# Recent cached values stored from SBUF, latents expanded in three fp32r passes, and the work of the latent pages moved forward

**Profile.** How to read it: one execution, slowest core, us unless ns; L and a number is a source line. 1 busy time by engine, 2 the same in 40 slices (tenths; PEclk the granted TensorE clock), 3 DMA queues, 4 the chain that set the end, 5 groups by cost and what they waited for, 6 DMA issues and landing times.

```text
span 332.0 us, 4484 instructions; the slowest of 8 cores (329.4 to 332.0 us)
## 1 busy us (share of the span) xinstructions
PE 304.3 (92%) x1766; PEld 216.8 (65%) x1766; DVE 219.1 (66%) x252; ACT 210.4 (63%) x304; POOL 43.2 (13%) x54
## 2 busy tenths in 40 slices
PE   0899999999999999789879988899999999999992
PEld 0688899888888344589666846555556668555550
DVE  0660349961568725723676769687998897996774
ACT  2656589432786664736874575869587667984471
POOL 0000140000013345313354301000000000000000
PEclk9999999999999999959999999999999999999998
DMA  6999995899898999999966776799999999999101
GB/s 155 327 319 288 288 318 210 177 147 246 221 320 239 155 172 271 226 251 269 296 220 233 256 244 231 224 351 317 322 354 320 339 341 337 346 335 342 67 0 34
DMA packets 14805, 83.88 MB, mean 253 GB/s; under 512 B 2487, under 2 KB 2500, under 8 KB 7232
## 3 DMA queue, kind: packets, MB, share of 16 engines
q1 hardware_dynamic: 12528, 78.14, 77.2%
q0 software_dynamic: 1968, 5.16, 6.1%
q10 hardware_dynamic: 288, 0.28, 0.7%
HBM read 82.95 MB, written 9.01 MB: 277 GB/s over the span
## 4 chain that ended last, share of the span: by engine, by line
PE 65%; DVE 12%; ACT 7%; DMA 7%; SPq 5%; issue 4%; DVEq 0%; ACTq 0%
PE ps L803 16%; PE ps L805 15%; PE ps L804 15%; DMA ring<-in_wst 7%; PE ps L934 4%; PE ps L793 3%; DVE ringLo L1334 3%; PE ps L1035 2%; PE ps L1037 2%; PE ps L1036 2%; ACT ringHi L486 2%; ACT moreHi L486 1%; SPq L415 1%; SPq L412 1%; PE ps L902 1%
## 5 line engine op out<-in xcount | busy, mean ns | idle before, releaser
L1334 DVE TENSOR_TENSOR ringLo<-ring,ringHi 128x2048 fp32r<-128x2048 f32 (+2 forms) x27 | 58.2, 2158 | 23.5 <-ACT ringHi L486 23.5
L803 PE MATMUL ps<-ringHi,xHi 128*128 128x512 f32 (+2 forms) x144 | 52.8, 367 | 10.8 <-DVE ringLo L1363 9.7
L486 ACT ACTIVATE ringHi<-ring 128x2048 fp32r<-128x2048 f32 (+2 forms) x27 | 48.7, 1808 | 15.3 <-PE ps L805 10.2
L804 PE MATMUL ps<-ringHi,xLo 128*128 128x512 f32 (+2 forms) x144 | 52.4, 364 | 0.0
L805 PE MATMUL ps<-ringLo,xHi 128*128 128x512 f32 (+2 forms) x144 | 52.2, 363 | 0.0
L803 PEld LDWEIGHTS ps<-ringHi,xHi 128*128 128x128 f32 x144 | 27.7, 192 | 15.3 <-DVE ringLo L1363 9.7
L805 PEld LDWEIGHTS ps<-ringLo,xHi 128*128 128x128 f32 x144 | 27.7, 192 | 4.0
L804 PEld LDWEIGHTS ps<-ringHi,xLo 128*128 128x128 f32 x144 | 27.7, 192 | 3.9
L1334 DVE TENSOR_TENSOR ringLo<-ring,moreHi 128x2048 fp32r<-128x2048 f32 x12 | 27.4, 2286 | 3.3 <-ACT moreHi L486 3.3
L805 PE MATMUL ps<-ringLo,fHi 128*68 128x512 f32 (+1 forms) x68 | 25.9, 380 | 0.0
L1334 DVE TENSOR_TENSOR moreLo<-more,ringHi 128x2048 fp32r<-128x2048 f32 x10 | 22.6, 2286 | 4.1 <-ACT ringHi L486 4.1
(11 more groups left out here) (324 smaller groups left out, 612.9 us busy)
## 6 DMA issues: line engine op xcount, KB each, us to landing
ring<-in_wst SPq DMA_DIRECT2D x34, 1024.0 KB, 9.7
more<-in_wst SPq DMA_DIRECT2D x14, 1024.0 KB, 9.0
out_o_ck<-in_ck SPq DMA_DIRECT2D x4, 1022.0 KB, 18.4
out_o_cv<-in_cv SPq DMA_DIRECT2D x4, 1022.0 KB, 20.8
ring<-in_wst SPq DMA_DIRECT2D x5, 768.0 KB, 7.0
xt<-in_xtok SPq DMA_DIRECT2D x4, 512.0 KB, 20.4
xRaw<-in_xT SPq DMA_DIRECT2D x3, 640.0 KB, 13.2
ring<-in_wst SPq DMA_DIRECT2D x2, 896.0 KB, 7.2
```

What stands on the lines that cost most here:

```text
L486: act.activation(high(name, 0, n), raw(name, 0, n), ACT.Copy).then_inc(w_hi, 1)
L803: mm(out, hi, wpart(name, 0, c0, n), start=first, stop=False)
L804: mm(out, lo, wpart(name, 0, c0, n), start=False, stop=False)
L1334: v.tensor_tensor(low(name, 0, n), raw(name, 0, n), high(name, 0, n).bitcast(F32), ALU.subtract).then_inc(w_lo, 1)
```

**Starting point.**

| | us |
|---|---|
| time, median of 3 runs | 333.58 (332.96 to 333.62) |
| the profiled execution's own time | 333.77 |
| its span, slowest core | 332.0 (cores 329.4 to 332.0) |
| PE, DVE, ACT, POOL busy | 304.3, 219.1, 210.4, 43.2 |

**Task.**

```python
def decompress(latent, lw):
    kv = (latent @ lw['w_kvb']).reshape(*latent.shape[:-1], H_A, NOPE_DIM + V_DIM)
    return rmsnorm(kv[..., :NOPE_DIM], lw['g_kn']), kv[..., NOPE_DIM:]
# mla_prompt: k_nope, v = decompress(latent of the 512 prompt tokens), causal attention
# mla_sample, per sample: lat = cached latent pages (16 pages of 128 rows x 256) + 4 new rows,
#   k_nope, v = decompress(lat), attention of the 4 new queries over 2052 keys
# dilated_sample, per sample:
    K = jnp.concatenate([k_buf, k_new], axis=1)      # 2048 cached rows of 512 + 4 new ones
    V = jnp.concatenate([v_buf, v_new], axis=1)
    ... attention over rows picked by (window, dilation) = (128,1), (512,4), (2048,16)
    return merged, K[:, -2048:], V[:, -2048:]        # the updated window buffers
```

**Patch.**

- The last 512 rows of the cached values are in SBUF anyway (pieces cv0 and cv1). They are stored from there to the output by GpSimd's queue, and the four DRAM-to-DRAM copies of cached values are shortened from 2044 to 1532 rows in all. The slots of cv0 and cv1 are free only after these stores.
- The prompt's latents are split into hi and lo, and va and kn are computed in three fp32r passes. The piece wkv (1024 KB, fp32) becomes wvt (512 KB, split into hi and lo); the key part takes the split copy that the pages already use.
- The latent pages 0 to 7 (pt0) come earlier in the ring, in the slot that cr0 frees, with other gates; their hi and lo are made earlier. The first halves of pages 0, 1 and 2 are computed before the page loop, between the window steps.
- Of the three copies issued behind wkt one remains there; the two others are issued behind g0_0 and u0_0, at the start of the feed-forward weights.
- Hi and lo of pt1, wo2 and wo3 are made in halves at other page steps, and some steps of ScalarE and VectorE are reordered.

The diff, with context and smaller parts left out:

```diff
@@ -66,8 +66,8 @@
 PIECES += [(f"qb{i}", 2 * QL, True) for i in range(3)]
-PIECES += [("wkv", 2048, False)] + [(f"ck{i}", 2 * NW * P, False) for i in range(2)] + [("wkt", 1024, False)]
-PIECES += [(f"pt{i}", 2048, True) for i in range(2)]
+PIECES += [("pt0", 2048, True), ("wvt", 1024, True)] + [(f"ck{i}", 2 * NW * P, False) for i in range(2)] + [("wkt", 1024, False)]
+PIECES += [("pt1", 2048, True)]
...
@@ -77,11 +77,13 @@
-GATES = {"pt0": (None, "kT3", "va0", "va1", "va2", "va3", "kn0", "kn1"), "pt1": ("ex2", "S2", "kn2", "kn3", "qx", "qA1", "sw0", "sw1"),
+GATES = {"pt0": (None, "kT1", "kT3", "qb1", "va0", "va1", "va2", "va3"), "pt1": ("ex2", "S2", "kn2", "kn3", "qx", "qA1", "sw0", "sw1"),
-COPIES = {"qs0": 3, "wkt": 3, "cv0": 1, "cv1": 1}
+COPIES = {"qs0": 3, "wkt": 1, "cv0": 1, "cv1": 1, "g0_0": 1, "u0_0": 1}
 WEIGHTS = [n for n, _, split in PIECES if split]
+WEIGHTS.remove("wvt")
+WEIGHTS.insert(WEIGHTS.index("pt0"), "wvt")
...
@@ -91,6 +93,8 @@
 for name in RINGED:
+    if name == "cv0":
+        slots.insert(4, slots.pop(0))
...
@@ -100,22 +104,26 @@
 ROT = 6
+AHEAD = 3
+LATER = ("pt1", "wo2", "wo3")
+HI_STEPS = (3, 4, 6, 7, 9, 11)
+LO_STEPS = (4, 5, 7, 8, 10, 11)
...
 UNITS += ["cqT", "lT0", "lT1", "lTn", "kTn", "kT0", "kT1", "qb0", "qb1", "kT2", "kT3", "qsT", "ex1", "va0", "va1", "S0", "va2", "va3", "S1", "T0"]
-UNITS += ["kn0", "kn1", "T1", "ex0", "ex2", "S2", "kn2", "kn3", "qx", "T2", "S3", "qA0", "qA1", "sw0", "sw1"]
-UNITS += ["qa", "rp0", "rp1", "rp2", "rp3", "nw", "T3"]
+UNITS += ["kn0", "kn1", "T1", "ex0", "ex2", "S2", "kn2", "qx", "kn3", "T2", "S3", "qA0", "qA1", "pa0", "sw0", "sw1"]
+UNITS += ["pa1", "qa", "pa2", "rp0", "rp1", "rp2", "rp3", "nw", "T3"]
...
 for i in range(NPG):
-    UNITS += [f"pa{i}", f"pb{i}"] + PAGE_STEPS.get(i, [])
+    UNITS += ([f"pa{i}"] if i >= AHEAD else []) + [f"pb{i}"] + PAGE_STEPS.get(i, [])
-ENDS = {"ks1": "ks4", "lk1": "lk4", "cq1": "cq0", "cr0": "cq1", "qs1": "qs", "vs1": "vs4", "qb2": "qb1", "wkv": "kn3", "wkt": "qa",
+ENDS = {"ks1": "ks4", "lk1": "lk4", "cq1": "cq0", "cr0": "cq1", "qs1": "qs", "vs1": "vs4", "qb2": "qb1", "wvt": "va3", "wkt": "qa",
...
@@ -173,7 +181,7 @@
         kA = at("kA", [P, NT, H, QK], o_x + 6144 * 4)
-        latT = at("latT", [P, KC, SEQ], o_x + 9216 * 4)
+        latHi, latLo = (at(n, [P, KC, SEQ], o, F32R) for n, o in (("latHi", o_x + 9216 * 4), ("latLo", o_x)))
...
@@ -361,6 +370,8 @@
                 wait_used(eng, AFTER[name])
+                if AFTER[name][:2] == "cv":
+                    eng.wait_ge(out_v, 32)
...
@@ -394,8 +405,8 @@
                 dst, src = ((o_ck, ck), (o_cv, cv))[z // 4]
-                n = (PAST - NQ) // 4
-                to, of = (x[z % 4 * n + r:(z % 4 + 1) * n + r, :].rearrange("r c -> (r c)").rearrange("(j a n) -> a j n", j=7, a=16)
+                n, runs = (((PAST - NQ) // 4, 7), ((PAST - REC - NQ) // 4, 4))[z // 4]
+                to, of = (x[z % 4 * n + r:(z % 4 + 1) * n + r, :].rearrange("r c -> (r c)").rearrange("(j a n) -> a j n", j=runs, a=16)
...
@@ -459,6 +470,11 @@
             gather_pages("pt1", pgt)
+            rec = o_cv[PAST - REC - NQ:PAST - NQ, :].rearrange("(t p) c -> p t c", p=P)
+            wait_piece(pool, "cv0")
+            pool.dma_start(rec[:, 0, :], ring[:, slot("cv0"), 3 * W:4 * W]).then_inc(out_v, 16)
+            wait_piece(pool, "cv1")
+            pool.dma_start(rec[:, 1:4, :], ring[:, slot("cv1"), 0:3 * W].rearrange("p (t c) -> p t c", t=3)).then_inc(out_v, 16)
...
@@ -484,6 +501,16 @@
                 act.activation(high(name, 0, n), raw(name, 0, n), ACT.Copy).then_inc(w_hi, 1)
+            def hi_first(name):
+                wait_piece(act, name)
+                wait_used(act, hi_after[name])
+                act.activation(high(name, 0, PIECE // 2), raw(name, 0, PIECE // 2), ACT.Copy)
+            def hi_second(name):
+                next(weights)
+                act.activation(high(name, PIECE // 2, PIECE // 2), raw(name, PIECE // 2, PIECE // 2), ACT.Copy).then_inc(w_hi, 1)
...
@@ -567,7 +594,7 @@
                 wait_full(act, f"lT{c}")
-                act.activation(latT[:, c, :], B(f"lT{c}")[:, :], ACT.Copy).then_inc(free[bank(f"lT{c}")], 1)
+                act.activation(latHi[:, c, :], B(f"lT{c}")[:, :], ACT.Copy).then_inc(lat_hi, 1)
...
@@ -583,13 +610,15 @@
             window_keys((0, 1))
+            window_keys((2,))
+            next_hi()
+            window_keys((3,))
...
                 act.activation(qS[0:RQ, i * HP:(i + 1) * HP, :].rearrange("p h d -> p (h d)"), b, ACT.Copy).then_inc(free[bank(f"qb{i}")], 1)
-            window_keys((2, 3))
...
@@ -626,23 +655,37 @@
             exp(2)
-            latent_keys((2, 3))
+            latent_keys((2,))
+            next_hi()
...
             act.activation(qX[:, :, :], B("qx")[:, 0:9 * HQ].rearrange("p (c n) -> p c n", c=9), ACT.Copy).then_inc(free[bank("qx")], 1)
+            latent_keys((3,))
             turned(2)
-            exp(3)
-            act.wait_ge(sums, summed("kn"))
-            rms_root("kn", nkn[:, :], nkn[:, :], NOPE)
...
                                ACT.Copy).then_inc(free[bank(f"qA{i}")], 1)
-            next_hi()
+            def first_half(i):
+                rows = NEW if i == NPG else slice(0, P)
+                a = "pan" if i == NPG else f"pa{i}"
+                if i >= 3:
+                    act.wait_ge(pg_sum, i - 2)
+                wait_full(act, a)
+                act.activation(sqPage[rows, i % 3, 0:272], B(a)[rows, 0:272], ACT.Square).then_inc(free[bank(a)], 1)
+            first_half(0)
+            exp(3)
...
                 act.activation(SW[:, i * 512:i * 512 + n], B(f"sw{i}")[:, 0:n], ACT.Copy).then_inc(free[bank(f"sw{i}")], 1)
+            first_half(1)
...
             act.activation(wkHi[:, :, 512:], B("qa")[:, 0:KC * HQ].rearrange("p (c n) -> p c n", c=KC), ACT.Copy).then_inc(qa_hi, 1)
+            act.wait_ge(sums, summed("kn"))
+            rms_root("kn", nkn[:, :], nkn[:, :], NOPE)
+            first_half(2)
...
@@ -653,11 +696,9 @@
                 rows = NEW if i == NPG else slice(0, P)
-                a, b = ("pan", "pbn") if i == NPG else (f"pa{i}", f"pb{i}")
-                if i >= 3:
-                    act.wait_ge(pg_sum, i - 2)
-                wait_full(act, a)
-                act.activation(sqPage[rows, i % 3, 0:272], B(a)[rows, 0:272], ACT.Square).then_inc(free[bank(a)], 1)
+                b = "pbn" if i == NPG else f"pb{i}"
+                if i >= AHEAD:
+                    first_half(i)
...
@@ -684,8 +725,8 @@
                     act.activation(KTA[0:QK, hd, :], B(f"KT{hd}")[0:QK, :], ACT.Copy).then_inc(free[bank(f"KT{hd}")], 1)
-                if i in (4, 7, 9):
-                    next_hi()
+                if i in HI_STEPS:
+                    (hi_first, hi_second)[HI_STEPS.index(i) % 2](LATER[HI_STEPS.index(i) // 2])
...
@@ -923,15 +965,18 @@
-            wkv = ring[:, slot("wkv"), :].rearrange("p (z c n) -> p z c n", z=2, c=KC)
-                z = ("kn", "va").index(kind)
...
                     for c in range(KC):
-                        ins = mm(b[:, :], latT[:, c, t * P:(t + 1) * P], wkv[:, z, c, :], start=(c == 0), stop=(c == KC - 1))
+                        hi, lo = latHi[:, c, t * P:(t + 1) * P], latLo[:, c, t * P:(t + 1) * P]
+                        if kind == "va":
+                            ins = passes(b[:, :], hi, lo, "wvt", c * W, W, c == 0, c == KC - 1)
+                        else:
+                            mm(b[:, :], hi, wkHi[:, c, 0:W], start=(c == 0), stop=False)
+                            mm(b[:, :], lo, wkHi[:, c, 0:W], start=False, stop=False)
+                            ins = mm(b[:, :], hi, wkLo[:, c, 0:W], start=False, stop=(c == KC - 1))
...
@@ -943,7 +988,7 @@
             end("ex1", mm(begin("ex1")[0:HQ, :], rep, qsS[0:RQ, :], start=True, stop=True))
-            wait_piece(pe, "wkv")
+            wait_weights("wvt")
...
@@ -954,6 +999,7 @@
             turned(0)
+            pe.wait_ge(wk_lo, 1)
...
@@ -961,7 +1007,7 @@
             scores(2)
-            decompress("kn", (2, 3))
+            decompress("kn", (2,))
...
@@ -971,6 +1017,7 @@
             end("qx", turn(b[:, 8 * HQ:9 * HQ], QR4[:, :, :].rearrange("p a r -> p (a r)")))
+            decompress("kn", (3,))
...
@@ -978,6 +1025,29 @@
                 end(f"qA{i}", ins)
+            def page_half(i, z):
+                unit = "ab"[z]
+                unit = f"p{unit}n" if i == NPG else f"p{unit}{i}"
+                rows = slice(0, RQ if i == NPG else P)
+                name = f"pt{i // 8}"
+                dst = begin(unit)[rows, 0:272]
+                w = slice(z * 272, (z + 1) * 272)
+                for c in range(KC):
+                    if i == NPG:
+                        hi, lo = lTnHi[:, c, :], lTnLo[:, c, :]
+                    else:
+                        k = (i % 8) * 256 + c * P
+                        hi, lo = high(name, k, P), low(name, k, P)
```

(81 more changed lines are left out.)

**Forecast.** TensorE's chain, mostly matmuls, was taken to set the end if DMA feeds weights earlier. Gains of 3.3, 1.5 and 2 us made 6.8, against perhaps half a microsecond of waits; forecast 327.0 us, range 322.5 to 332.0.

**Effect.** The edit saved 1.4% of the run time.

The changed kernel takes 329.01 to 329.66 us against 333.38 us before: ratio 0.9862, 95% interval 0.9822 to 0.9903. Measured a second time, beside the last experiments, the ratio was 0.9899 (0.9835 to 0.9964). In two more of the first four executions one of the eight cores ran at a mean clock of 0.966 or 0.967 and held the program up to 334.5 and 334.8 us; they are left out, and with them the median of four is 332.1.

A forecast was written before the change was run, and what follows sets the result against it.

The forecast's parts named there:

- 1.5 us for the wait: Before the rotary page scores: most of TensorE's 2.0 us wait for ScalarE goes, counted as 1.5 us gained.
- 2 us for the clock: Between 140 and 150 us: clock 0.66 loses about 3.4 us; with page halves filling the idle time, 2 us return.
- credited the page halves: Before the rotary page scores: halves of pages fill TensorE's gap and help the clock; their own work only moves.
- The latent expansion: Keys and values from the prompt's latents: three passes, 48 matmuls, take 11.0 us instead of 14.35, 3.3 us less.
- half a microsecond for waits: Loss set against the gain: new lo parts of the latents and the ring's wait for stores may cost this.
- a term that the prediction put at nothing: Weight loading: 0.5 MB less of weights was credited with no gain.
- The moved copies and the shorter ones: Two 0.78 MB copies mostly fit DMA idle time in the late pages; 1 MB less read adds nothing.
- The strongest way to the other side: Feed-forward start: moved copies delay weights 6.5 us, ring runs dry, TensorE waits; 335 us; slower overall given 0.09.

**Why the prediction was right in its range, though one term failed and one was missing.**

The forecast was 327.0 us against 333.6, a gain of 6.6 (its own sum, 6.8 less 0.5, gives 6.3). The gain was 4.6 us by the ratio of 0.9862, and 4.0 between the measured times, 333.4 and 329.0 to 329.7. The outcome lies in the range and on the forecast side, but one term of the sum was wrong by about 4 us up to the last page, and one of 2 us was left out. These two errors partly cancel, and that is luck.

**The main cause of the gain** is the order of the splits into high and low parts, and of the small steps around them, on ScalarE and VectorE. Before, the split of pages 0 to 7 stood on ScalarE (1.9 us) ahead of the copies of the cached scores. TensorE waited 2.0 us for these, on every core, and the clock of the slowest core was 0.66 in the 10 us from 140 us on. ScalarE's rows of the kernel before:

```profile
137.01 1.90 ACT L486 ACTIVATE ringHi<-ring 128x2048 fp32r<-128x2048 f32 x1
138.81 0.96 ACT L643 ACTIVATE SW<-ps 128x512 f32<-128x512 f32 x2
```

and of the changed one:

```profile
131.63 1.91 ACT L503 ACTIVATE ringHi<-ring 128x2048 fp32r<-128x2048 f32 x1
...
138.67 1.16 ACT L682 ACTIVATE SW<-ps 128x512 f32<-128x512 f32 x2 [0.54 <-PE ps L1061]
```

ScalarE now waits for TensorE there, not the other way round. With the page halves back in the loop, putting this split and the steps around it back in their old order cost 3.6 us between the first value expansion and the first turning of the keys (32.30 to 35.86). A wait of 3.4 us came back, with a clock of 0.50 between 140 and 145 us, and the ratio to before went from 0.9898 to 0.9981. The split was not moved by itself, so its own share is argued from the rows. The prediction had 1.5 us for the wait and 2 us for the clock: 3.5. That step was right in size, though it credited the page halves with part of it. Those halves mostly move: with them alone back in the loop the three stretches up to the last page grew by 0.4 to 1.1 us, and the ratio to before was 0.9898, no different. The growth is a short dip of the clock (0.66 to 0.80 between 140 and 145 us) that seven of eight cores then had, three in the changed kernel.

**The second cause was left out of the sum.** The order in the page loop gave 2.1 us: with the splits on ScalarE and VectorE whole again at the old page steps, and VectorE's two small steps of the window maximum in their old places, the page loop took 39.35 us instead of 37.27. TensorE's waits of 1.7 us and 1.3 us were back, and two waits for the probabilities, 1.2 us together, which the new order has in their place, were gone. The part from the last page to the feed-forward weights was 0.5 us shorter, so 1.6 us are left of the 2.1. The waits of 1.7 us (for ST, the turned scores) and 1.3 us (for m, the window maximum) could be read before the change in the same list as the 2.0 us, and the diff cuts the splits that stand ahead of those steps in two; the prediction spoke of neither.

**The latent expansion was mis-sized.** The prediction took 14.35 - 11.0 = 3.3 us off it, and half a microsecond for waits. Expanding in plain fp32 again lengthened its stretch by only 2.0 us (2.4 against the changed kernel measured again), and shortened the one ahead by 3.0 (14.27 to 11.25). So, up to the last page, the three passes with all that they bring cost 1.0 us (0.6 in the repeat) instead of gaining 3.3. There are two reasons. First, the first fp32r matmul of each burst takes about 0.2 us more than the others; in the chain that ended last in the changed kernel a burst of 12 begins at 113.92 and ends at 116.87 us, 2.95 us, where 12 x 0.23 would be 2.76 and plain fp32 took 3.63:

```profile
113.92 0.43 PE ps L844
114.35 0.23 PE ps L845
...
116.87 1.01 PE ps L944 x4
```

The 48 matmuls come in five bursts, three of 12 and two of 6, and take 11.95 us in all from their starts in this trace, where the prediction had 11.0.

Second, the low part of the turned latents is VectorE's subtraction straight from PSUM, so VectorE now gives back the two banks that ScalarE's copy gave back before. The query expansion takes these same banks next, while VectorE is in the middle of weight splits. VectorE's rows in the changed kernel, where the second subtraction stands behind a split of 1.75 us:

```profile
101.08 0.68 DVE L1500 TENSOR_TENSOR latLo<-ps,latHi 128x512 fp32r<-128x512 f32 x1
101.68 1.75 DVE L1391 TENSOR_TENSOR ringLo<-ring,ringHi 128x1536 fp32r<-128x1536 f32 x1
...
103.55 0.68 DVE L1500 TENSOR_TENSOR latLo<-ps,latHi 128x512 fp32r<-128x512 f32 x1
```

TensorE's rows in the same core, the slowest:

```profile
101.91 0.36 PE L844 MATMUL ps<-ringHi,cqHi 128*68 128x384 f32 x1 [0.71 <-DVE latLo L1500]
...
104.29 0.39 PE L844 MATMUL ps<-ringHi,cqHi 128*68 128x384 f32 x1 [1.13 <-DVE latLo L1500]
104.52 0.43 PE L845 MATMUL ps<-ringHi,cqLo 128*68 128x384 f32 x1
104.75 0.53 PE L846 MATMUL ps<-ringLo,cqHi 128*68 128x384 f32 x1
105.07 0.53 PE L844 MATMUL ps<-ringHi,cqHi 128*68 128x384 f32 x1
```

All eight cores have the two waits, 0.7 and 1.1 us. On this core alone the starts behind them lie 0.32 us apart, where 0.17 us is usual for this shape. The clock in two windows of 5 us of this core, and in the same two of core 0:

```profile
100.00:105.00 5.00, 3.16 (x23) 2.28 (x21) 5.00 (x7) 4.17 (x10) 3.73 (x5) 0.96 0.67 239
105.00:110.00 5.00, 5.00 (x25) 4.19 (x24) 2.20 (x3) 2.04 (x3) 0.94 (x1) 0.70 0.56 149
...
100.00:105.00 5.00, 3.19 (x21) 2.48 (x21) 4.66 (x5) 3.14 (x9) 2.43 (x3) 1.00 0.78 253
105.00:110.00 5.00, 4.37 (x26) 3.20 (x24) 3.50 (x8) 3.28 (x7) 1.30 (x2) 1.00 0.81 237
```

So the same waits cost one core of eight its clock as well: that core took 15.37 us for this stretch, the others 14.27, and it was the slowest of the execution. The 3.0 us lost on the median core (11.25 to 14.27) hold nothing of the clock. With the two banks given back by ScalarE's copy (low part of the latents left out, same instructions) the stretch fell from 14.27 to 12.62 us, which shows that 1.65 of its 3.0 us belong to the banks. Of the rest, 0.8 us was TensorE's wait for the turned window queries, behind the split of the new piece (1.2 us on VectorE); 0.6 us has no owner.

In the whole time the expansion looks otherwise, and the prediction's size for it is nearly met by another way than its own. The kernel with the plain fp32 expansion had a ratio of 0.9971 (0.9950 to 0.9993) to the kernel before, against 0.9862 and 0.9899 for the changed one, which is 2.4 to 3.6 us more. In its profiled execution it lost time behind the last page: two cores waited 2.6 and 2.4 us for the latent pages that are gathered a second time for the values, and ran at about half clock behind that. It also loads 0.5 MB more, a term that the prediction put at nothing; whether that makes those pages late was not tried.

That short waits between groups of matmuls can lower the clock is also what the Trainium skill says, page "TensorE: Matmul & The Clock Gate", section "A second HAM failure mode: psum-queue depth-cycling"; the trace agrees on one core of eight, with 0.70 behind waits of 0.7 and 1.1 us; on the seven others the same waits left the clock at 1.00. The same page, section "Architectural detail: the array is 16× 32×32, not 1× 128×128", says that ScalarE and VectorE take their instructions strictly in order, and the waits for small steps named here have this form: a step of 0.2 to 0.7 us behind a split of 1.2 to 2.3 us.

**The moved copies and the shorter ones: no harm to the feed-forward part, as forecast, but gathers ahead of it that land later.** From the first feed-forward matmul to TensorE's end it is 110.44 us before and 110.45 after. The strongest way to the other side, a ring run dry in the feed-forward part, didn't come about. But the moved copies, issued at about 165 and 170 us, may do more than fill idle time: the DMA share between 180 and 200 us is 0.98 (0.69 before), and the last gathers of the value pages, issued in that time, take 9 to 11 us to land instead of 4 to 6, on the cores whose trace has the landing. Before, TensorE waited for them on no core; in the changed kernel it waited 0.7 us on one core, and in the variant whose banks ScalarE gives back 0.6 to 1.0 us on three. That the moved copies are the cause is likely but not shown, as no run puts them back. In four of the nine executions of the changed kernel a core had a mean clock of 0.977 or less, in none of 44 of the kernel before one under 0.980; what lowers it was not tried. With all rows of the values copied again the gathers were as late (about 10 to 11 us), so the stores from SBUF alone don't explain it. That these stores are worth nothing is not shown either: with all rows copied again the ratio was 0.9960 (0.9926 to 0.9995), beside 0.9899 (0.9835 to 0.9964) for the changed kernel.

The parts up to the last page together: +1.0 (expansion and what stands ahead of it), -0.4 to -1.1 (halves), -3.6 (early split and the steps around it), -2.1 (page loop) make -5.1 to -5.8 us, beside -4.6 measured (89.87 to 85.22); undone one at a time, the parts need not add up exactly.

**What to carry to other kernels.**

Where TensorE sets the order, the worth of a change on ScalarE or VectorE is read from TensorE's list of waits: each wait of 1 to 3 us whose releaser is a small step behind a large split is a gain to be looked for by moving or halving the split, and the slow clock behind the wait may double it. When a high and low split reads PSUM, ask which engine gives the bank back afterwards, and who takes that bank next: a saving of 2 us in matmuls was turned into a loss of 1 us, up to the last page, by this handover and the work put in front of it. When copies are moved into idle time of the DMA, ask which gather is issued in that time and how much slack it has: here its landing went from 4 to 6 us to 9 to 11 us, and two variants that were shorter up to the last page were no faster in the whole time, and waited for it on three and four of their cores. And look at the other cores before building on rows of the slowest: its slow clock at 105 us was its own.

**What the runs showed of the hardware that was not expected.**

- The clock may fall behind short idling, and need not: 3.16 us busy of 5 (100 to 105 us, longest single wait 1.1 us) were followed by a clock of 0.70 in the next 5 us on one core, and 3.19 us busy of 5 with the same waits by 1.00 on another. Behind a wait of 2.6 us it was 0.50 and 0.53 for the two next windows of 5 us.
- An indirect gather that is released by TensorE's own step kept its distance to it (0.56 us) in every run, while its landing went from 4 to 6 us (DMA share 0.61 to 0.84) to 9 to 11 us (share 0.97 to 1.00).
- In the chain that ended last the first fp32r matmul of 512 columns in a burst took 0.43 us, the following ones 0.23.
- On all 8 cores the feed-forward part took the same time within 0.1 us (110.42 to 110.47 in the changed kernel), while the time at which cq was turned differed by 2.4 us (96.07 to 98.48). The time of such a program is that of its slowest core, and effects of 1 us were seen in the stretches before they were seen in the whole.
